# Weighted sums of layer 0's second tile on four column groups of 32

## The diff under test

For the blocks the selector shrinks from 64 to 32 columns and the features are cut in four quarters of 256: quarter q goes to PSUM partitions 32q to 32q+31. A step has four matmuls of 32 x 256 in place of two of 64 x 512. 32 rows hold the tokens of two blocks, so there are three groups of blocks (0, 1), (2), (3, 4) in place of (0, 1, 2), (3, 4), with other tokens in the blocks 0 to 2. Each group's rows are added to the residual by quarters, and each query is moved in three pieces instead of two.

```diff
-GROUPS = ((32, 3), (0, 2))
+GROUPS = ((32, 2), (64, 1), (0, 2))
+GROUP_OF = (0, 0, 1, 2, 2)
+GROUP_FROM = (0, 2, 3)
+QUARTER = P // 4
+QCOLS = D // 4
+GROUP_AT = ((2, 0), (2, QCOLS), (3, 0))
...
-    i = UNITS[u][2]
-    return (2, i) if i < FIRST_GROUP else (3, i - FIRST_GROUP)
+    group = GROUP_OF[UNITS[u][2]]
+    return group, UNITS[u][2] - GROUP_FROM[group]
...
-        sel64 = place("sel64", [P, NBLOCK, T1])
+        sel32 = place("sel32", [P, NBLOCK, QUARTER])
...
                     if by_token(u):
-                        bank, at_group = group_place(u)
-                        first, final = at_group == 0 and k == 0, u in (PH + FIRST_GROUP - 1, U1 - 1) and k == TOP - 1
+                        group, at_group = group_place(u)
+                        first, final = at_group == 0 and k == 0, at_group == GROUPS[group][1] - 1 and k == TOP - 1
...
-                    for j in range(1 if layer or m else 2):
-
-                        rows = slice(0, P) if layer or m else slice(j * HALF, (j + 1) * HALF)
-                        cols = slice(0, T1) if layer or m else rows
-                        to = 2 if layer else bank if m else j
+                    if by_token(u):
+
+                        bank, to = GROUP_AT[group]
+                        for q in range(4):
+                            last = pe.matmul(ps[q * QUARTER:(q + 1) * QUARTER, bank, to:to + QCOLS], diag[:, n % DIAGS, 0:QUARTER],
+                                             places(slot(n))[:, D + q * QCOLS:D + (q + 1) * QCOLS], start=first, stop=final)
+                    for j in range(0 if by_token(u) else 1 if layer else 2):
+
+                        rows = slice(0, P) if layer else slice(j * HALF, (j + 1) * HALF)
+                        cols = slice(0, T1) if layer else rows
+                        to = 2 if layer else j
                         for half in range(2):
...
                 for group, (t0, units) in enumerate(GROUPS):
-                    first = group * FIRST_GROUP
+                    first = GROUP_FROM[group]
...
-                eye = twin[:, 0:T1] if layer else sel64[:, u - PH, :] if by_token(u) else ident[:]
-                wide = P if u < PH else T1
+                eye = twin[:, 0:T1] if layer else sel32[:, u - PH, :] if by_token(u) else ident[:]
+                wide = P if u < PH else QUARTER if by_token(u) else T1
...
-            def add_rows(r0, rn, bank, at, half):
-
-                cs, rows, src = slice(half * 512, (half + 1) * 512), slice(r0, r0 + rn), half * HALF + at
-                return dve.tensor_tensor(xr[rows, 1, cs], xr[rows, 1, cs], ps[src:src + rn, bank, :], ALU.add)
-
-            def close_first_group():
+            def add_rows(group, q):
+
+                r0, units = GROUPS[group]
+                rn, (bank, at) = units * TB, GROUP_AT[group]
+                rows, cs = slice(r0, r0 + rn), slice(q * QCOLS, (q + 1) * QCOLS)
+                return dve.tensor_tensor(xr[rows, 1, cs], xr[rows, 1, cs], ps[q * QUARTER:q * QUARTER + rn, bank, at:at + QCOLS], ALU.add)
+
+            def close_first_groups():
 
                 dve.wait_ge(values_done, (PH + FIRST_GROUP) * TOP)
-                for half in range(2):
-                    add_rows(32, 32, 2, 0, half)
-                    add_rows(64, 16, 2, 32, half)
+                for group in range(2):
+                    for q in range(4):
+                        add_rows(group, q)
...
             for half in range(2):
-                add_rows(0, 32, 3, 0, half).then_inc(xn_ready, 1)
+                add_rows(2, 2 * half)
+                add_rows(2, 2 * half + 1).then_inc(xn_ready, 1)
...
-    group = n >= FIRST_GROUP
-    return GROUPS[group][0] + GROUPS[group][1] * turn + n - group * FIRST_GROUP
+    group = GROUP_OF[n]
+    return GROUPS[group][0] + GROUPS[group][1] * turn + n - GROUP_FROM[group]
```

More of the change, by code:

```diff
@@ L419, in _ @@
             pool.dma_start(grow[:], i["grow"][0].partition_broadcast(P)).then_inc(rows_loaded, 16)
-            for t, s in ((skT, "skT"), (iota, "iota"), (twin, "twin"), (slopes, "slopes"), (spx, "spx"), (sel64, "sel64"), (skip, "skip"),
+            for t, s in ((skT, "skT"), (iota, "iota"), (twin, "twin"), (slopes, "slopes"), (spx, "spx"), (sel32, "sel32"), (skip, "skip"),
                          (own_row, "own_row")):
@@ L1511, in _ @@
                     if (u, b) == (PH + 3, 2):
-                        close_first_group()
+                        close_first_groups()
             t0, tn = TILES[1]
@@ L1708, in shared_constants @@
     t = np.arange(TB)
-    sel64 = np.zeros((PH, TB, NBLOCK, T1))
+    sel32 = np.zeros((PH, TB, NBLOCK, QUARTER))
     for n in range(NBLOCK):
-        sel64[:, t, n, block_position(n, t) - GROUPS[n >= FIRST_GROUP][0]] = 1
-    out["sel64"] = sel64.reshape(P, NBLOCK, T1)
+        sel32[:, t, n, block_position(n, t) - GROUPS[GROUP_OF[n]][0]] = 1
+    out["sel32"] = sel32.reshape(P, NBLOCK, QUARTER)
     sel, t = np.zeros((OWN0 + T1, T1)), np.arange(T1)
```

## The computation

```python
def peer_block(h, w_q, sub_keys, u_tab, v_tab):
    T = h.shape[0]
    q = (h @ w_q).reshape(T, PEER_HEADS, 2, D_HALF)
    s = jnp.einsum('thpe,pke->thpk', q, sub_keys).astype(jnp.float32)
    ...
    expert = e1 * N_KEYS + e2
    g = jax.nn.softmax(top_s, axis=-1)
    a = jnp.einsum('td,thkd->thk', h, u_tab[expert]).astype(jnp.float32)
    coef = (g * jax.nn.gelu(a)).astype(h.dtype)
    return jnp.einsum('thk,thkd->td', coef, v_tab[expert])
...
x = x + peer(rmsnorm(x, p['ffn_norm'][layer]), ...)     # 1024 features, 256 prompt + 32 sample tokens over the cores
```

## The kernel as it stood

| | before |
|---|---|
| time, median of 3 runs | 1077.79 us (1077.25 to 1081.77) |
| profiled execution | 1081.1 us |
| its span, slowest core (core 2) | 1079.6 us |
| spans of all cores | 1040.1 to 1079.6 us |
| busy TensorE / VectorE / ScalarE / GpSimd | 72 / 52 / 36 / 31 % of the span |
| chain that ended last | DMA 49%, TensorE 30%, issue 7%, VectorE 6%, ScalarE 5% |
| L678 (weighted sums), all of the program | 1472 records of 860 ns |

### Its profile

The page is one execution under the profiler, slowest core; times in us unless marked ns, Lnnn a source line. Parts: engine busy times, 40 slices in busy tenths (PEclk is TensorE's granted clock), DMA queues, the critical chain, the costliest instruction groups (busy, mean ns, idle before and its releaser), DMA issues.

```text
span 1079.6 us, 12819 instructions; the slowest of 8 cores (1040.1 to 1079.6 us)
## 1 busy us (share of the span) xinstructions
PE 774.8 (72%) x3446; PEld 362.7 (34%) x3446; DVE 566.4 (52%) x1388; ACT 385.7 (36%) x1097; POOL 331.8 (31%) x307
## 2 busy tenths in 40 slices
PE   7999998576666676655575566898899546665664
PEld 6899552243323232211111011454376302110110
DVE  3622246445545454555555578769733466553433
ACT  4541023434243433343433435546513223332222
POOL 1100004323233332333333346445700133342320
PEclk8999999677768666755656588998999956555555
DMA  8999819999999999999999778840089499999994
GB/s 263 324 312 307 278 70 287 332 326 329 331 328 336 335 334 328 337 330 337 333 335 337 281 265 291 294 176 1 2 239 318 134 334 328 337 336 334 336 339 139
DMA packets 50663, 305.38 MB, mean 283 GB/s; under 512 B 12328, under 2 KB 12376, under 8 KB 14744
## 3 DMA queue, kind: packets, MB, share of 16 engines
q0 software_dynamic: 41344, 243.38, 67.2%
q1 hardware_dynamic: 9248, 61.17, 17.7%
HBM read 352.19 MB, written 2.65 MB: 329 GB/s over the span
## 4 chain that ended last, share of the span: by engine, by line
DMA 49%; PE 30%; issue 7%; DVE 6%; ACT 5%; POOL 2%; ACTq 0%; DVEq 0%; POOLq 0%; SPq 0%
DMA ring<-in_uv,expert 46%; PE ps L678 9%; PE ps L559 5%; PE ps L546 3%; DVE ring L1428 3%; PE ps L735 2%; DMA late<-in_uv,expert 2%; POOL ring L474 2%; PE ps L581 1%; ACT diag L1087 1%; PE ps L723 1%; PE ps L517 1%; PE ps L776 1%; PE ps L518 1%; PE ps L519 1%
## 5 line engine op out<-in xcount | busy, mean ns | idle before, releaser
L678 PE MATMUL ps<-ring,diag 64*64 64x512 f32 (+1 forms) x1472 | 386.5, 860 | 260.7 <-ACT diag L1087 260.0
L474 POOL DMA_INDIRECT ring<-in_uv,expert x256 | 297.5, 1162 | 549.9 <-PE ps L678 419.1
L678 PEld LDWEIGHTS ps<-ring,diag 64*64 64x64 f32 (+1 forms) x1472 | 76.3, 170 | 528.2 <-issue 526.2
L1428 DVE SCALAR_TENSOR_TENSOR ring<-ring,hrow 128x1024 f32<-128x1024 f32 x128 | 156.0, 1225 | 174.1 <-DMA ring<-in_uv,expert 170.5
L1428 DVE SCALAR_TENSOR_TENSOR ring<-ring,hq 128x1024 f32<-128x1024 f32 x64 | 78.3, 1225 | 100.1 <-DMA ring<-in_uv,expert 99.1
L1079 ACT ACTIVATE coef<-coef,stat 128x1 f32<-128x1 f32 x128 | 37.6, 294 | 228.7 <-DVE ring L1428 206.0
L1428 DVE SCALAR_TENSOR_TENSOR ring<-ring,qT 128x1024 f32<-128x1024 f32 x64 | 77.2, 1223 | 36.8 <-DMA ring<-in_uv,expert 29.9
L1079 ACT ACTIVATE coef<-coef 128x1 f32<-128x1 f32 x144 | 29.1, 202 | 188.0 <-DVE ring L1428 186.6
L1081 ACT ACTIVATE coef<-coef,gate 128x1 f32<-128x1 f32 x272 | 80.1, 295 | 26.3 <-ACT coef L1079 1.5
L1087 ACT ACTIVATE diag<-ident,coef 128x128 f32<-128x128 f32 x128 | 51.4, 401 | 18.7 <-ACT coef L1081 0.4
L559 PE MATMUL ps<-ring,uT 128*128 128x512 f32 (+1 forms) x128 | 56.7, 594 | 0.0
(11 more groups left out here) (259 smaller groups left out, 863.7 us busy)
## 6 DMA issues: line engine op xcount, KB each, us to landing
late<-in_peer_q SPq DMA_DIRECT2D x13, 1024.0 KB, 12.1
ring<-in_w_in_v SPq DMA_DIRECT2D x8, 1024.0 KB, 21.9
ring<-in_w_in_u SPq DMA_DIRECT2D x8, 1024.0 KB, 32.5
ring<-in_w_out SPq DMA_DIRECT2D x8, 1024.0 KB, 20.1
ring<-in_uv,expert POOLq DMA_INDIRECT x256, 19.4
ring<-in_peer_q SPq DMA_DIRECT2D x3, 1024.0 KB, 7.5
late<-in_w_k SPq DMA_DIRECT2D x3, 1024.0 KB, 11.6
late<-in_w_v SPq DMA_DIRECT2D x3, 1024.0 KB, 11.4
```

The lines of the kernel that those rows point to most:

```text
L474: pool.indirect_dma_start(places(slot(n)), None, i[f"uv{layer}"], bass.IndirectOffsetOnAxis(expert[:, u, k:k + 1], 0), bounds_check=limit, ...
L678: last = pe.matmul(ps[half * HALF:(half + 1) * HALF, to, :], diag[rows, n % DIAGS, cols], places(slot(n))[rows, at:at + 512], start=first, ...
L1428: dve.scalar_tensor_tensor(out=rows, in0=rows, scalar=1.0, in1=h, op0=ALU.mult, op1=ALU.mult, accum_out=coef[:, n:n + 1]).then_inc(dots_do ...
```

## Expected

It took GpSimd's waits for TensorE's weighted sums as the bound in part of layer 0's second tile; shorter sums save 9 us at most, VectorE leaves about half: 1077.8 - 4 = 1074 us, range 1066 to 1082.

## Timing with the edit

The edit cost 0.77% of the run time.

The change makes the kernel slower: 1088.55 us against 1078.48 us before (median of 11 runs each, on one chip). The ratio is 1.0077, with a 95% interval of 1.0054 to 1.01. Executions in which the cores of a die ran at a lower clock and took some per cent longer are left out of the ratios and of the medians by core, and counted in the medians of all runs.

The account below looks back on a forecast made before the run.

Parts of the forecast that it names:

- the adds and the query moves: At the ends of groups: adds become more and shorter, query moves gain one each; both called small, no size given.
- the steps that wait for transfers: Of 68 steps after 640 us in layer 0's second tile, some 7 fours wait for transfers and gain nothing.
- The step on the sums' length: Weighted sums on TensorE: four concurrent groups of 256 columns take about 0.46 us a step instead of 0.91.
- The step from there to the time: Second tile: some 5 fours gain 1.8 us each, 9 us at most; VectorE leaves about half, so 4 us off.
- The strongest way to the other side: Less busy TensorE gets a lower clock, doubling projections and slowing attention: 8 us net, 1083 us; slower by over 0.5%: 0.16.
- bytes stop limiting the gathers: From 650 to 750 us the DMA share falls from 0.84 to 0.30, while TensorE is busy 45.5 of 50 us.

## Afterwards

### Why the prediction was wrong

Forecast were 1074 us, 4 us less than before, with a range up to 1082; it became 1088.55 us, 10 us more.

The main cause of the measured outcome is the token layout, which the prediction put at nothing without a reason: it priced the length of a sum, called the adds and the query moves small, counted the steps that wait for transfers as they were, and said nothing of the other tokens that each block gathers. With nothing changed but the layout, and the old two matmuls of 64 columns, the kernel took 1.0071 times the time of before (1.0056 to 1.0087); the whole change took 1.0077 times (1.0054 to 1.01). With the whole change but each block gathering as many tokens as before (so that some needed tokens are left out and others gathered in their place), it took 1.0019 times (1.0003 to 1.0034). On cores 1 to 3 the three blocks of rows 32 to 79 gathered 10, 11 and 11 tokens of 16; now they gather 8, 8 and 16. The first two blocks leave DMA idle (share 0.56 and 0.68 where it was 0.74 and 0.81 on core 3), and get no shorter for gathering less: they take 44.3 and 42.3 us where they took 44.4 and 39.3. The third finds the DMA engines full at 0.97, and takes 48.2 us in place of 40.3. What the DMA engines left idle in the first two isn't given back: the three take 134.8 us in place of 124.0. The cores 4 to 7, which gather everything in either layout, stayed where they were at 1070 to 1072 us. The numbers of tokens stood in the kernel's own tables; they needed no trace.

The step on the sums' length held. Four matmuls of 32 columns x 256 on four column groups do run at the same time: three steps in a row, 24 records, take 1.50 us at a granted clock of 1.00, so 0.50 a step, where I estimated 0.46 and the pair of 64 columns took 0.91 for as many columns in all (four records of 512, now eight of 256). Timeline of TensorE after, core 3 (start us, length us, operation):

```profile
719.47 1.50 PE L680 MATMUL ps<-ring,diag 128*32 128x256 f32 x24
```

The Trainium skill, "TensorEngine Tiling (Array Packing)", section Performance Considerations, puts weights of 32 columns at 4x column tiling; two groups became four here, and the step fell by a factor of 1.8.

The step from there to the time failed as well. It held some 20 steps to be bound by their sums, which shorter sums would relieve by 9 us at most, and took half of that, 4 us, as what VectorE would leave. With the loads of before (each block gathering as many tokens as before the change), the column groups brought no gain but 0.2% of loss. One candidate is visible: TensorE's granted clock has two levels, 1.2 and 2.4 GHz, and with less streaming it stood more often on the lower one. On core 3, with the loads of before, the mean was 0.71 from 643 to 684 us where it had been 0.92, and 0.79 from 684 to 732 us where it had been 0.96; with the whole change it was 0.64 and 0.86. At the lower level four short steps take 3.64 us, as long as four of the old ones at the upper level, 3.65 us, and the projections between them take 3.68 us instead of 2.00. TensorE on core 3 after the change:

```profile
743.90 3.68 PE L734 MATMUL ps<-hbT,ring 128*128 128x64 f32 x16
747.51 3.64 PE L680 MATMUL ps<-ring,diag 128*32 128x256 f32 x32
751.08 2.00 PE L734 MATMUL ps<-hbT,late 128*128 128x64 f32 x16
```

The Trainium skill, "TensorE: Matmul & The Clock Gate", Part 1, gives 1.2 GHz as the clock gate's state when TensorE is idle and 2.4 GHz as that when it is busy; the three lines agree, with 16 records of the same projection in 3.68 us at a granted clock of 0.50 and then in 2.00 us at 1.00.

The strongest way to the other side was named as this clock: projections twice as long and the attention behind the stage at the lower level, at 8 us net. Its sum doesn't come out: 8 us more than 1077.8 is 1086, and more than 1074 is 1082, not the 1083 that was given. The fall in the stage was seen, the price was wrong: with the loads of before the lower clock went with 0.2% of loss, about 2 us. The attention did not start at the lower level there: core 3 was granted 1.00 from 786 to 800 us and 0.97 from 800 to 850 us. That the time came near 1083 and beyond it is thus no proof of this way; the layout brought it there. When products without a reader held the clock up (0.88 from 643 to 684 us and 1.00 from 684 to 732 us) the time was 0.9999 times that of before (0.9987 to 1.001). That interval overlaps the one without these products, and the products themselves held TensorE for 0.64 us a step. How the missing gain of 4 us divides between the lower clock and VectorE, GpSimd and the gathers is therefore open. The shorter adds and the third query move are in that run too, so no cost of theirs is left to be seen, unless the shorter sums hide it.

A last slip was the core. The prediction read core 2 alone, where the last two blocks gather nothing and TensorE is busy for 45.5 of 50 us from 700 us on, and said of it that bytes stop limiting the gathers. Core 3, only 1.7 us shorter in that profile, gathers 8 of 16 tokens in these blocks and has a DMA share of 0.76 from 732 to 765 us. It ended last in 8 of 10 executions after the change, and on another chip in 15 of 18 of the kernel before.

### What to carry to other kernels

When a change of tiling moves items between stages, count the load of each stage on each core before costing an instruction. Here gathers run only 8 slots ahead of the sums, and 8, 8 and 16 tokens cost 0.7% more time than 10, 11 and 11, although the sum is the same. Halving a matmul's streaming where TensorE is only partly busy can lower its clock (here from 0.92 to 0.71 in one stretch, at the same loads); look at the granted clock of the stretch before counting the gain, and look at more than the slowest core when others are within a per cent.

### What the runs showed of the hardware

The clock fell also on cores whose time hardly changed: on core 5 the DMA share is 0.99 from 605 to 725 us in both kernels, the clock went from 0.67 to 0.59, and the span from 1069.8 to 1072.4 us in the two profiles; over the executions on one chip (medians) it was 1061.0 us before and 1061.6 us with the column groups and the loads of before. On this core, where the DMA engines are full, the lower clock went with 0.6 us. Core 5 before, then after (length, busy us of TensorE, its weight loads, VectorE, ScalarE and GpSimd, granted clock, DMA share, GB/s):

```profile
605.00:725.00 120.00, 79.91 (x268) 30.46 (x264) 72.47 (x174) 45.54 (x134) 40.37 (x37) 0.67 0.99 335
605.00:725.00 120.00, 58.52 (x392) 27.24 (x393) 73.24 (x181) 44.80 (x134) 43.20 (x36) 0.59 0.99 333
```

Two products of 128x128 with a zero selector, issued between tiled sums, took 0.64 us at full clock, or 0.16 us a record. Records of the same shape in an unbroken run of the key projection took 0.117 us, 32 of them in 3.74 us, also at a granted clock of 1.00. Why a record takes longer between tiled sums wasn't tried. Core 3 before:

```profile
675.27 3.74 PE L710 MATMUL ps<-hT,late 128*128 128x128 f32 x32
```
